# A two-layer streaming encoder on one core: the mean of squares a step earlier, two weight splits later, down-projection loads in another order, and output tokens ahead of the last tile

## The chip, the core and the metric

The kernel runs on one core of one Trainium2 chip. The metric is device time in microseconds. The core has five engines with queues of their own: TensorE (PE, matrix products into PSUM; PEld is its weight load), VectorE (DVE), ScalarE (ACT), GpSimd (POOL) and SyncE (SP, which here only issues DMAs). They meet through semaphores alone.

## What is computed

Two layers over 512 prompt tokens and 64 sample tokens (NT = 576, h is 1024 x 576). Each layer is a half-step SwiGLU, a token mixing with three kinds of heads, and a second half-step SwiGLU; at the end stands one RMSNorm.

```python
def ffn_half(x, g, wg, wu, wd):
    h = rmsnorm(x, g)
    return x + 0.5 * ((jax.nn.silu(h @ wg) * (h @ wu)) @ wd)

def layer(h, pos, cache, n1, w1g, w1u, w1d, nm, w_in, ...):
    h = ffn_half(h, n1, w1g, w1u, w1d)
    z = rmsnorm(h, nm) @ w_in
    m, st = token_mix(z, pos, ...)   # chunk MLP | sliding-window GQA | latent attention
    h = h + m @ w_out
    h = ffn_half(h, n2, w2g, w2u, w2d)
    return h, st
```

The norm's division is left out of the operands: the products use h times the gain, and 1/rms per token is applied to what comes out. So the mean of squares of h is needed only some time after the first products have begun.

## The kernel before

Everything stays transposed in SBUF: h is 8 tiles of 128 channels by 576 tokens. Every matrix operand is split into a high and a low fp32r part, and a product is three matmuls (high by high, high by low, low by high). ScalarE makes a high part (a copy), VectorE or GpSimd the low part (a subtraction), and TensorE uses both.

The program runs four FFN phases: phases 0 and 1 are the two FFNs of layer 0, 2 and 3 those of layer 1. Between phases 0 and 1, and between 2 and 3, lies a mixing. Each FFN is a gate/up part (L1623, L1665) and a down projection (L1759). Both multiply block matrices in a Strassen-like form. The down projection has seven stages in the order M2, M1, M7, M6, M5, M3, M4. Each has 3 groups of weight rows (n = 3 times the stage + g) and each group is split in two units (u, `unit_high` on ScalarE, `unit_low` on VectorE), for pairs of output tiles pp = 0 and 1. Split units lie in a ring of four buffers. Six stages go group by group; M4 goes tile by tile: for pp = 0 its units are 36 to 38, for pp = 1 units 39 to 41, and each pp has two tiles (pl = 0, 1) of 33 matmuls. VectorE empties the four tiles of M4 into h rows 4 to 7 (`tile_out_of`), and M3's sums into h rows 0 to 3 (`pair_out`), both for part of the tokens.

Weight blocks that a stage needs as sums or differences are made by GpSimd's DMAs that add into SBUF (L1003, the accumulates). The plain loads of the groups are on SP's queue (`group(n, ...)`): group 12 to 14 are for M5, 18 to 20 for M4.

At a seam to a mixing, ScalarE makes x_high (L1073) and VectorE x_low (L2057) of each tile of h as it comes, and, for the norm, ScalarE squares each tile (L1068, L1236) and VectorE adds the squares (L2063) into sq_sum. The step z:k (the first product of the mixing) starts when six x_lows are there. The step sumx multiplies sq_sum by a constant matrix (L1589); ScalarE's root, VectorE's reciprocal and scaled cosine and sine tables follow, then rot:k, which empties z:k's PSUM pair.

The mixing's order is written out by hand in PLAN: each word is a step of all engines, the number behind @ is the PSUM pair (0 to 3) that it fills, `w:` is ScalarE's high part of a weight slot, `d:` a load. Each engine takes its own part of every step in this order. TensorE's step waits until the pair's last user is emptied.

At the end of phase 3 come the last squares, the products of squares with a constant (L1997, sums per token) and the transposes of y (L1992, y_chunk), token tile by token tile; `early_tokens` does those of token tiles 0 and 1.

## Time and profile before

| | before |
|---|---|
| three runs, median (lowest, highest) | 2009.72 us (2008.13, 2011.73) |
| the profiled execution | 2011.73 us, span 2009.6 us |
| TensorE busy | 1980.3 us, 99% |
| VectorE busy | 1675.6 us, 83% |
| ScalarE busy | 1038.3 us, 52% |
| GpSimd busy | 438.7 us, 22% |
| mean granted TensorE clock | 0.994 |
| HBM read | 216.28 MB, 109 GB/s over the span |

A busy share is an average over the whole span. A timeline row gives the start, the duration, engine, line, operation, tiles, shapes and count, and in brackets how long the engine had been idle and who ended that. A window row gives what each engine was busy in a stretch, the granted clock of TensorE (1.00 is 2.4 GHz, 0.50 is 1.2 GHz), the busy share of the 16 DMA engines and what they moved. Times are counted from the start of the span.

### The profile page before, as it was taken

Reading aid. Unit: us, or ns where it says so; the run is one execution under the profiler, and the core shown is the slowest. Engines: PE = TensorE matmul, PEld = TensorE weight load, DVE = VectorE, ACT = ScalarE, POOL = GpSimd, SP = SyncE. Lnnn points to the kernel's source line nnn. Section 1 sums busy time; section 2 is a strip of 40 time slices with the busy share of each in tenths; the row PEclk is TensorE's granted clock in tenths of the full one; section 3 lists DMA queues with packets and bytes.
Section 4 is the critical chain, followed back from the end, with each engine's and each line's share of the span. In section 5 each row is a group of like instructions: output and inputs, shape, how many; then the busy total and the mean of one; then the engine's idle time right before and its main releaser. Section 6 shows DMA issues by size and latency. Waiting matters only on the chain.

```text
span 2009.6 us, 39883 instructions
## 1 busy us (share of the span) xinstructions
PE 1980.3 (99%) x14990; PEld 1924.3 (96%) x14990; DVE 1675.6 (83%) x2329; ACT 1038.3 (52%) x1779; POOL 438.7 (22%) x278
## 2 busy tenths in 40 slices
PE   9999999999999999999999999998999999999998
PEld 8999999999879999999999999998987899999997
DVE  7999998865667999998899999888467599999886
ACT  6544455564646444455564444555546464444554
POOL 1222212142021222212022221212321213222120
PEclk9999999999999999999999999999999999999998
DMA  4322269542122232369623232994221123232892
GB/s 137 99 90 92 95 207 197 125 118 68 35 56 84 85 104 83 99 195 192 157 85 105 84 96 94 245 217 92 80 61 45 55 72 105 84 104 83 231 225 68
DMA packets 215921, 228.55 MB, mean 114 GB/s; under 512 B 35712, under 2 KB 169088, under 8 KB 215808
## 3 DMA queue, kind: packets, MB, share of 16 engines
q1 hardware_dynamic: 184064, 171.68, 27.5%
q0 software_dynamic: 29632, 53.22, 15.0%
q10 hardware_dynamic: 2112, 2.10, 0.3%
q8 instruction: 77, 1.26, 0.3%
q14 instruction: 36, 0.29, 0.1%
HBM read 216.28 MB, written 3.62 MB: 109 GB/s over the span
## 4 chain that ended last, share of the span: by engine, by line
PE 87%; DVE 7%; ACT 3%; issue 2%; DMA 0%; DVEq 0%; SPq 0%; ACTq 0%
PE pair L1623 44%; PE pair L1759 22%; PE pair L1572 14%; PE pair L1913 1%; DVE t_parts L2236 1%; PE pair L1893 1%; PE pair L1904 1%; ACT square L1062 1%; PE pair L1899 1%; PE pair L1936 1%; PE pair L1921 1%; DVE t_parts L2530 1%; DVE x_low L2057 1%; DVE chunk_low L2525 0%; DVE rms L2592 0%
## 5 line engine op out<-in xcount | busy, mean ns | idle before, releaser
L1623 PE MATMUL pair<-t_parts,chunk_high 128*128 128x288 f32 x4480 | 893.8, 295 | 2.1 <-issue 1.6
L1623 PEld LDWEIGHTS pair<-t_parts,chunk_high 128*128 128x128 f32 x4480 | 718.9, 188 | 3.9 <-DVE chunk_low L2201 3.1
L1623 PE MATMUL pair<-t_parts,chunk_low 128*128 128x288 f32 x2240 | 661.1, 295 | 0.0
L1759 PE MATMUL pair<-down_operand,w_high 128*128 128x288 f32 x2112 | 421.7, 295 | 0.0
L1623 PEld LDWEIGHTS pair<-t_parts,chunk_low 128*128 128x128 f32 x2240 | 420.9, 188 | 0.0
L1107 ACT ACTIVATE chunk_high<-chunk_sum 128x512 fp32r<-128x512 f32 x320 | 199.4, 631 | 379.8 <-DVE chunk_sum L2189 185.8
L966 POOL TENSOR_TENSOR chunk_low<-set_raw,chunk_high 128x512 fp32r<-128x512 f32 x160 | 233.3, 1468 | 709.1 <-ACT chunk_high L1107 709.1
L1759 PEld LDWEIGHTS pair<-down_operand,w_high 128*128 128x128 f32 x2112 | 338.7, 188 | 0.0
L1759 PE MATMUL pair<-down_operand,w_low 128*128 128x288 f32 x1056 | 311.0, 295 | 0.0
L2201 DVE TENSOR_TENSOR chunk_low<-chunk_sum,chunk_high 128x512 fp32r<-128x512 f32 x320 | 207.1, 689 | 7.8
L1759 PEld LDWEIGHTS pair<-down_operand,w_low 128*128 128x128 f32 x1056 | 198.7, 188 | 0.0
L960 POOL TENSOR_TENSOR w_low<-raw,w_high 128x1024 fp32r<-128x1024 f32 (+1 forms) x46 | 114.0, 2484 | 350.8 <-ACT w_high L1055 350.7
L1107 ACT ACTIVATE chunk_high<-set_raw 128x512 fp32r<-128x512 f32 x240 | 145.4, 619 | 0.0
L1191 ACT ACTIVATE down_operand<-hidden 128x1152 fp32r<-128x1152 f32 (+1 forms) x72 | 78.1, 1085 | 113.9 <-PE pair L1759 83.3
L2101 DVE TENSOR_TENSOR down_operand<-hidden,down_operand 128x1152 fp32r<-128x1152 f32 (+1 forms) x72 | 90.4, 1255 | 46.8 <-ACT down_operand L1191 46.8
L2107 DVE TENSOR_TENSOR w_low<-down_block,w_high 128x1024 fp32r<-128x1024 f32 (+1 forms) x96 | 107.0, 1131 | 12.5 <-ACT w_high L1200 10.6
L1200 ACT ACTIVATE w_high<-down_block 128x1024 fp32r<-128x1024 f32 (+1 forms) x96 | 94.0, 983 | 41.3 <-PE pair L1759 20.4
L1572 PE MATMUL pair<-x_high,w_high 128*128 128x288 f32 x448 | 99.6, 304 | 6.1 <-DVE x_low L2057 6.1
L1126 ACT ACTIVATE outputs<-outputs 128x576 f32<-128x576 f32 x88 | 59.3, 687 | 87.5 <-DVE outputs L2270 87.4
L1003 POOL DMA_DIRECT2D down_block<-in_w_down_dram x36 | 46.5, 1292 | 260.0 <-DVE w_low L2107 238.6
L1572 PE MATMUL pair<-x_high,w_low 128*128 128x288 f32 x448 | 97.1, 299 | 0.0
L1572 PE MATMUL pair<-x_low,w_high 128*128 128x288 f32 x448 | 97.0, 299 | 0.0
(298 smaller groups left out, 3387.1 us busy)
## 6 DMA issues: line engine op xcount, KB each, us to landing
set_raw<-in_w_gate_dram SPq DMA_DIRECT2D x44, 1024.0 KB, 5.3
set_raw<-in_w_up_dram SPq DMA_DIRECT2D x43, 1024.0 KB, 5.3
...
```

The costliest lines, as they stand in the source:

```text
L960: nc.gpsimd.tensor_tensor(**low_of(s, slot_size(s))).then_inc(low_ready, 1)
L966: nc.gpsimd.tensor_tensor(out=cl[:, j], in0=set_raw[b][:, :, int(j == A12), 0:P], in1=ch[:, j].bitcast(F32), op=ALU.subtract).then_inc(low ...
L1107: nc.scalar.activation(ch[:, j], src, ACT.Copy).then_inc(chunk_high, 1)
L1126: nc.scalar.activation(g, g, ACT.Silu).then_inc(silu_done, 1)
L1191: nc.scalar.activation(parts_of(n)[0], hid[:, tiles, cols], ACT.Copy).then_inc(x_high, 1)
L1200: nc.scalar.activation(ring_part(wh, u), src, ACT.Copy).then_inc(w_high, 1)
L1572: mm = nc.tensor.matmul(ps[p][:, half, 0:HALF], w, x[:, half * HALF:(half + 1) * HALF], start=first and k == 0 and q == 0, stop=last and k ...
L1623: mm = nc.tensor.matmul(out, c[:, j, p, :], tr[p // 2][:, seat(p), x, t, :], start=p == 0 and n == 0, stop=p == KP - 1 and n == 2)
L1759: mm = nc.tensor.matmul(out, wt, x[:, k, :], start=g == 0 and k == 0 and i == 0, stop=g == GROUPS - 1 and k == GROUP_K[g] - 1 and i == 2)
L2101: nc.vector.tensor_tensor(low, hid[:, tiles, cols], high.bitcast(F32), ALU.subtract).then_inc(x_low, 1)
L2107: nc.vector.tensor_tensor(ring_part(wl, u), src, ring_part(wh, u).bitcast(F32), ALU.subtract).then_inc(w_low, 1)
L2201: nc.vector.tensor_tensor(cl[:, j], src, ch[:, j].bitcast(F32), ALU.subtract).then_inc(low_by_dve, 1)
```

## The change

1. In PLAN, sumx stands directly behind z:k, ahead of z:v; PSUM pairs 1 and 3 are exchanged from there on. 2. On SP, the loads of groups 12, 13 and 14 wait for the first accumulates (M7) to land; group 18 is no longer held until unit 27 is split. 3. On ScalarE, the high parts of units 40 and 41 come after the first tiles of the next step; the first tile's square goes to sq_tmp as the others do. 4. On VectorE, both pair_outs stand ahead of unit 39's low part, units 40 and 41 behind the first evictions, and the first square is added like the others. 5. On TensorE, the early tokens stand ahead of M4's last tile in phase 3.

```diff
-PLAN = """z:k@0 w:q0 d:q2 w:q1 d:q3 z:v@2 sumx@1 sw:k w:q2 d:va0 rot:k z:q0@3 tw@0 z:q1@2 ...
+PLAN = """z:k@0 w:q0 d:q2 sumx@1 w:q1 d:q3 sw:k z:v@2 w:q2 d:va0 rot:k z:q0@1 tw@0 z:q1@2 ...
...
@@ SP, down
+                lows_made(sp, ph, 6)
+                for signal in wz_added:
+                    sp.wait_ge(signal, 16 * (3 * ph + 1))
+                group(12, KH, second)
+                group(13, KH, second)
                 group(14, KH, second)
-                lows_made(sp, ph, 4)
-                group(12, KH, second)
-                lows_made(sp, ph, 6)
-                group(13, KH, second)
+                sp.wait_ge(prod_ready, (ph + 1) * KF)
+                used_units(sp, ph, 2)
+                group(18, 0, second)
                 lows_made(sp, ph, 28)
-                group(18, 0, second)
                 group(19, 0, second)
@@ ScalarE
                 unit_high(ph, 39)
-                unit_high(ph, 40)
...
-            def first_square(layer):
-                act.wait_ge(h_ready, updates(layer, 0) + 1)
-                act.wait_ge(cleared, 3 * layer + 1)
-                nc.scalar.activation(sq_sum[:, :], h[:, 0, :], ACT.Square).then_inc(sq_made, 1)
...
-                    if m == 1:
+                    if m == 2:
+                        unit_high(ph, 40)
                         unit_high(ph, 41)
                     absorb(m, count, layer * KD + G_MIX)
                     if m == 0:
-                        first_square(layer)
+                        down_square(layer, 0, 0)
...
(down to gate/up)
-                    if m == 0:
+                    if m == 3:
+                        unit_high(ph, 40)
                         unit_high(ph, 41)
@@ TensorE, down
                         if pl == 0:
                             mm.then_inc(tile_done, 1)
-                if between is not None:
-                    between()
+                            if pp and between is not None:
+                                between()
@@ VectorE, down
                 pair_out(ph, 0)
+                pair_out(ph, 1)
                 unit_low(ph, 39)
-                pair_out(ph, 1)
-                unit_low(ph, 40)
-                unit_low(ph, 41)
@@ VectorE, down to mixing
-                dve.sem_inc(sq_added, 1)
                 lows(0)
                 lows(1)
                 tile_out_of(ph, 0)
+                square_of(0)
+                unit_low(ph, 40)
                 lows(2)
+                unit_low(ph, 41)
                 lows(3)
@@ VectorE, end of phase 3
                             tile_out_of(ph, 0)
+                            unit_low(ph, 40)
+                            unit_low(ph, 41)
@@ VectorE, down to gate/up
                     elif m == 4:
+                        unit_low(ph, 40)
+                        unit_low(ph, 41)
                         tile_out_of(ph, 1)
```

TensorE, start of the mixing of layer 0. The first two rows are the last matmuls of z:k in the program before, then follow z:v and its end, sumx, and the first of z:q0.

```order
L1572 MATMUL pair<-x_high,w_low_55 128x288 x2
L1572 MATMUL pair<-x_high,w_high_52 128x288 [waits low_ready]
...
L1572 MATMUL pair<-x_high,w_low_56 128x288 x2
L1589 MATMUL pair<-sq_sum,mean_d 128x288 [waits sq_added]
L1589 MATMUL pair<-sq_sum,mean_d 128x288
L1572 MATMUL pair<-x_high,w_high_53 128x288 [waits low_ready]
```

The same place on TensorE in the changed program:

```order
L1573 MATMUL pair<-x_high,w_low_55 128x288 x2
L1590 MATMUL pair<-sq_sum,mean_d 128x288 [waits sq_added]
L1590 MATMUL pair<-sq_sum,mean_d 128x288
L1573 MATMUL pair<-x_high,w_high_52 128x288 [waits low_ready]
...
L1573 MATMUL pair<-x_high,w_low_56 128x288 x2
L1573 MATMUL pair<-x_high,w_high_53 128x288 [waits low_ready,act_step]
```

sumx, with its wait for all additions of squares, has moved from behind z:v (48 matmuls on w_high_52 and w_low_56) to ahead of it.

VectorE in phase 1, the end of a down projection before a gate/up, before the change. w_low_56, 57 and 58 are here units 39, 40 and 41; t_parts and b are the operand parts for the next gate/up, L2138 to L2144 are a pair_out, and L2155 and L2158 a tile_out.

```order
L2107 TENSOR_TENSOR w_low_56<-down_weights_82,w_high_52 128x1024 [waits down_high]
L2138 TENSOR_TENSOR down_u<-pair,down_u 128x576 [waits down_sum,down_used]
L2140 SCALAR_TENSOR_TENSOR down_u<-down_u,rms 128x576 [waits down_sum]
L2144 TENSOR_TENSOR h<-down_u,h 128x2x288 [waits c11_added,down_sum]
L2107 TENSOR_TENSOR w_low_57<-down_weights_80,w_high_53 128x1024 [waits down_high]
L2107 TENSOR_TENSOR w_low_58<-down_weights_83,w_high_54 128x768 [waits down_high]
L2530 SCALAR_TENSOR_TENSOR t_parts_63<-h,gains,t_parts_63 128x288 [waits down_low,down_x_low,t_high0]
```

The same place on VectorE in the changed program:

```order
L2145 TENSOR_TENSOR h<-down_u,h 128x2x288 [waits c11_added,down_sum]
L2108 TENSOR_TENSOR w_low_56<-down_weights_82,w_high_52 128x1024 [waits down_high]
L2535 SCALAR_TENSOR_TENSOR t_parts_63<-h,gains,t_parts_63 128x288 [waits down_low,down_x_low,t_high0]
L2535 SCALAR_TENSOR_TENSOR b_0_69<-h,gains,b_0_69 128x288 [waits b12_high]
L2535 SCALAR_TENSOR_TENSOR t_parts_63<-h,gains,t_parts_63 128x576 [waits t_high1]
L2156 SCALAR_TENSOR_TENSOR down_c_89<-pair,rms 128x288 [waits c22_added,c21_added,down_tile_done]
L2159 TENSOR_TENSOR h<-down_c_89,h 128x288 [waits down_sum]
L2535 SCALAR_TENSOR_TENSOR t_parts_63<-h,gains,t_parts_63 128x288 [waits t_high0]
L2535 SCALAR_TENSOR_TENSOR b_0_69<-h,gains,b_0_69 128x288 [waits b12_high]
L2108 TENSOR_TENSOR w_low_57<-down_weights_80,w_high_53 128x1024 [waits down_high]
L2108 TENSOR_TENSOR w_low_58<-down_weights_83,w_high_54 128x768 [waits down_high]
```

Between the low parts of unit 39 and unit 40 stood one pair_out; now seven instructions on h stand there.

TensorE at the end of phase 3 in the changed program; w_high_52 and w_low_56 are the first group of M4's last tile, y_in the output tokens:

```order
L1760 MATMUL pair<-hidden_parts,w_low_58 128x288
L1998 MATMUL pair<-mean_d,sq_sum 128x1 [waits sq_made,sq_added,h_ready]
L1998 MATMUL pair<-mean_d,sq_tmp 128x1
L1998 MATMUL pair<-mean_d,sq_sum 128x1
L1998 MATMUL pair<-mean_d,sq_tmp 128x1
L1993 MATMUL pair<-ident,y_in 128x128 [waits y_ready]
L1993 MATMUL pair<-ident,y_in 128x128 x15
L1760 MATMUL pair<-hidden_parts,w_high_52 128x288 x2
```

Before, these six rows of L1997 and L1992 stood behind the last L1759, 33 matmuls later.

## Rows read from the trace of the kernel before

**Rows 1.** The page, busy time of each engine over the span.

```profile
PE 1980.3 (99%) x14990; PEld 1924.3 (96%) x14990; DVE 1675.6 (83%) x2329; ACT 1038.3 (52%) x1779; POOL 438.7 (22%) x278
```

**Rows 2.** Waits of TensorE, whole span: us in total, times, longest.

```profile
PE pair L1572 <- DVE x_low L2057: 6.1, 3, 2.5
PE pair L1839 <- DVE kT L2641: 5.1, 2, 3.7
```

**Rows 3.** Timeline, TensorE, start of layer 0's mixing: start, us, what [idle before].

```profile
397.40 0.53 PE L1572 MATMUL pair<-x_high,w_high 128*128 128x288 f32 x2 [2.52 <-DVE x_low L2057]
...
411.61 1.13 PE L1589 MATMUL pair<-sq_sum,mean_d 128*128 128x288 f32 x4
...
420.71 0.66 PE L1839 MATMUL pair<-ident,w_s 128*128 128x128 f32 x4 [1.41 <-DVE kT L2641]
```

**Rows 4.** Timeline, TensorE, the same in layer 1.

```profile
1379.50 0.85 PE L1572 MATMUL pair<-x_high,w_high 128*128 128x288 f32 x2 [2.51 <-DVE x_low L2057]
...
1393.86 1.13 PE L1589 MATMUL pair<-sq_sum,mean_d 128*128 128x288 f32 x4
...
1405.11 1.11 PE L1839 MATMUL pair<-ident,w_s 128*128 128x128 f32 x4 [3.74 <-DVE kT L2641]
```

**Rows 5.** Timeline, VectorE: layer 0's last x_low and add, layer 1's last add.

```profile
403.45 0.82 DVE L2057 SCALAR_TENSOR_TENSOR x_low<-h,gains,x_high 128x576 fp32r<-128x576 f32 x1 [0.91 <-ACT x_high L1073]
...
409.21 0.76 DVE L2063 TENSOR_TENSOR sq_sum<-sq_sum,sq_tmp 128x576 f32<-128x576 f32 x1 [0.83 <-ACT sq_tmp L1068]
...
1391.02 0.76 DVE L2063 TENSOR_TENSOR sq_sum<-sq_sum,sq_tmp 128x576 f32<-128x576 f32 x1 [0.83 <-ACT sq_tmp L1068]
```

**Rows 6.** Windows: stretch, its us, busy of each engine, PEclk, DMA share, GB/s.

```profile
394.90:397.40 2.50, 0.00 (x1) 0.01 (x1) 2.47 (x5) 1.44 (x2) 0.24 (x1) 1.00 0.34 77
1380.00:1383.00 3.00, 3.00 (x15) 3.00 (x14) 2.87 (x5) 1.63 (x2) 1.07 (x1) 0.53 0.33 67
1405.10:1410.00 4.90, 4.89 (x21) 4.89 (x22) 1.71 (x3) 1.54 (x2) 2.12 (x1) 0.50 0.40 112
1998.00:2010.00 12.00, 6.13 (x29) 5.19 (x29) 3.29 (x7) 2.94 (x7) 0.00 (x0) 0.50 0.53 197
```

**Rows 7.** Window, matmuls of L1759 alone, M4 of phase 1.

```profile
984.85:1002.30 17.45, 17.45 (x134) 17.41 (x132) 1.00 0.20 63
```

**Rows 8.** Timeline, layer 0's seam to the mixing: VectorE, then GpSimd.

```profile
392.81 2.94 DVE L2063 TENSOR_TENSOR sq_sum<-sq_sum,sq_tmp 128x576 f32<-128x576 f32 x1
...
392.26 2.88 POOL L960 TENSOR_TENSOR w_low<-raw,w_high 128x1024 fp32r<-128x1024 f32 x1 [18.62 <-ACT w_high L1055]
```

**Rows 9.** Timeline, phase 1's M4: VectorE, then TensorE's first matmul behind M4.

```profile
989.08 1.22 DVE L2107 TENSOR_TENSOR w_low<-down_weights,w_high 128x1024 fp32r<-128x1024 f32 x1
...
992.52 2.22 DVE L2107 TENSOR_TENSOR w_low<-down_weights,w_high 128x1024 fp32r<-128x1024 f32 x2
...
996.25 0.45 DVE L2155 SCALAR_TENSOR_TENSOR down_c<-pair,rms 128x288 f32<-128x288 f32 x1
...
1002.33 0.30 PE L1665 MATMUL pair<-t_parts,chunk_high 128*128 128x288 f32 x1
```

**Rows 10.** Timeline, end of phase 3: TensorE, then ScalarE.

```profile
1991.87 0.35 PE L1997 MATMUL pair<-mean_d,sq_sum 128*128 128x1 f32 x2 [2.68 <-ACT sq_tmp L1268]
...
1996.27 1.73 PE L1992 MATMUL pair<-ident,y_in 128*128 128x128 f32 x7 [0.82 <-ACT root_tok L1547]
...
1991.28 0.78 ACT L1268 ACTIVATE sq_tmp<-h 128x288 f32<-128x288 f32 x2 [0.61 <-DVE sq_sum L2487]
```

**Rows 11.** Windows of phase 0's down projection, and ScalarE's first block of M6.

```profile
307.00:311.00 4.00, 4.00 (x33) 4.00 (x32) 3.90 (x4) 3.73 (x5) 1.06 (x1) 1.00 0.66 94
311.00:351.00 40.00, 40.00 (x303) 40.00 (x302) 32.51 (x31) 20.55 (x23) 11.67 (x9) 1.00 1.12 205
351.00:365.00 14.00, 14.00 (x107) 14.00 (x106) 12.75 (x13) 7.21 (x7) 1.28 (x1) 1.00 1.13 278
...
316.86 1.06 ACT L1200 ACTIVATE w_high<-down_block 128x1024 fp32r<-128x1024 f32 x1 [1.54 <-PE pair L1759]
```

More of the change, by code:

```diff
@@ L192 @@
 MLA_TILES = [1, 3, 4, 2, 0]
-PLAN = """z:k@0 w:q0 d:q2 w:q1 d:q3 z:v@2 sumx@1 sw:k w:q2 d:va0 rot:k z:q0@3 tw@0 z:q1@2 w:q3 d:va1 sw:q1 rot:q1 w:va0 d:u0
-tc@0 w:va1 d:u1 sw:q0 ex:0 rot:q0 z:q2@1 z:q3@0 sw:q2 tv@3 rot:q2 w:u0 d:ckv sw:q3 S:0@2 E:0 z:va0@1 rot:q3 z:va1@2
-w:u1 d:cq0 T:0@0 tva:0@1 S:1@3 S:2@0 E:1 tva:1@1 w:ckv d:cq1 z:u0@2 w:cq0 d:cq2 T:1@1 E:2 z:u1@3 w:cq1 d:kpe O:0@0
-O:1@1 w:cq2 d:qn a:0@2 a:1@0 T:2@1 z:ckv@2 w:kpe d:A0 S:3@0 S:4@1 E:3 z:cq0@2 T:3@0 sumkv@3 w:qn d:A1 E:4 z:cq1@2
@@ L197 @@
-O:2@1 w:A0 d:B0 S:5@3 z:cq2@2 T:4@1 E:5 z:kpe@0 d:in2 O:3@3 O:4@1 S:6@0 T:5@3 qn:0@1 E:6 sumq@3 S:7@2 rep@0 T:6@1 w:A1
-d:B1 tckv@3 qp@0 A:3@1 E:7 rkv@0 O:6@3 O:5@1 S:8@0 rot:qp@2 T:7@3 E:8 vc:0@1 kn:1@3 A:1@2 S:9@1 T:8@3 rot:kpe@2 E:9
-kn:0@0 vc:1@3 O:8@1 O:7@0 T:9@3 MS:0@2 ME:0 qn:1@0 A:4@3 w:B0 d:B2 MT:0@2 tk@1 MS:1@0 O:9@2 MO:0@1 ME:1 w:B1 d:B3
-MS:2@3 tkpe@1 A:5@0 MT:1@1 MS:3@2 ME:2 A:7@1 A:0@3 A:2@0 MT:2@1 B:0@3 ME:3 MO:2@1 w:B2 d:st d:C0 MO:1@2 MS:4@3 MT:3@0
-ME:4 B:2@2 MS:5@3 MT:4@0 ME:5 A:6@2 MS:6@0 MO:3@3 MT:5@1 MS:7@2 ME:6 MO:5@3 w:B3 d:C1 MO:4@1 B:1@0 MT:6@1 ME:7 B:3@3
@@ L202 @@
-MS:8@2 ex:1 MT:7@1 ME:8 B:5@0 MO:6@2 MO:7@1 MS:9@0 MT:8@2 ME:9 B:4@3 MT:9@0 w:C0 B:6@2 MO:8@3 MO:9@0 B:7@1 w:C1""".split()
+PLAN = """z:k@0 w:q0 d:q2 sumx@1 w:q1 d:q3 sw:k z:v@2 w:q2 d:va0 rot:k z:q0@1 tw@0 z:q1@2 w:q3 d:va1 sw:q1 rot:q1
+w:va0 d:u0 tc@0 w:va1 d:u1 sw:q0 ex:0 rot:q0 z:q2@3 z:q3@0 sw:q2 tv@1 rot:q2 w:u0 d:ckv sw:q3 S:0@2 E:0 z:va0@3 rot:q3
+z:va1@2 w:u1 d:cq0 T:0@0 tva:0@3 S:1@1 S:2@0 E:1 tva:1@3 w:ckv d:cq1 z:u0@2 w:cq0 d:cq2 T:1@3 E:2 z:u1@1 w:cq1 d:kpe
+O:0@0 O:1@3 w:cq2 d:qn a:0@2 a:1@0 T:2@3 z:ckv@2 w:kpe d:A0 S:3@0 S:4@3 E:3 z:cq0@2 T:3@0 sumkv@1 w:qn d:A1 E:4
@@ new lines @@
+z:cq1@2 O:2@3 w:A0 d:B0 S:5@1 z:cq2@2 T:4@3 E:5 z:kpe@0 d:in2 O:3@1 O:4@3 S:6@0 T:5@1 qn:0@3 E:6 sumq@1 S:7@2 rep@0
+T:6@3 w:A1 d:B1 tckv@1 qp@0 A:3@3 E:7 rkv@0 O:6@1 O:5@3 S:8@0 rot:qp@2 T:7@1 E:8 vc:0@3 kn:1@1 A:1@2 S:9@3 T:8@1
+rot:kpe@2 E:9 kn:0@0 vc:1@1 O:8@3 O:7@0 T:9@1 MS:0@2 ME:0 qn:1@0 A:4@1 w:B0 d:B2 MT:0@2 tk@3 MS:1@0 O:9@2 MO:0@3 ME:1
+w:B1 d:B3 MS:2@1 tkpe@3 A:5@0 MT:1@3 MS:3@2 ME:2 A:7@3 A:0@1 A:2@0 MT:2@3 B:0@1 ME:3 MO:2@3 w:B2 d:st d:C0 MO:1@2
+MS:4@1 MT:3@0 ME:4 B:2@2 MS:5@1 MT:4@0 ME:5 A:6@2 MS:6@0 MO:3@1 MT:5@3 MS:7@2 ME:6 MO:5@1 w:B3 d:C1 MO:4@3 B:1@0
@@ L203 @@
+MT:6@3 ME:7 B:3@1 MS:8@2 ex:1 MT:7@3 ME:8 B:5@0 MO:6@2 MO:7@3 MS:9@0 MT:8@2 ME:9 B:4@1 MT:9@0 w:C0 B:6@2 MO:8@1 MO:9@0
+B:7@3 w:C1""".split()
 MIX = [t.partition("@")[0] for t in PLAN]
@@ L1269, in down_to_gate_up @@
                     for m in range(4):
-                        if m == 1:
+                        if m == 2:
+                            unit_high(ph, 40)
                             unit_high(ph, 41)
@@ L1284, in room @@
                 def room(m):
-                    if m == 0:
+                    if m == 3:
+                        unit_high(ph, 40)
                         unit_high(ph, 41)
```

## The prediction

> **What bounds the kernel now.** Read the busy times first: TensorE works 1980.3 of 2009.6 us [rows 1]. Only TensorE's gaps, its clock, and work put into its queue can move the time. The list of waits by TensorE comes next: 6.1 us for x_low (parts of x for z:k), 5.1 us for kT [rows 2]; the list charges none to a down projection (L1759). So the edits to the down weights' loads have nothing to win on TensorE, and the edits at the seams have at most some 10 us. Then the timelines of those seams.
>
> Layer 0, down to mixing: TensorE stops 2.52 us before z:k (397.40, waiting for the sixth x_low), does z:k and z:v, the mean of squares (sumx) at 411.61, z:q0, and waits 1.41 us at tw (transposes of w_s, 420.71) until VectorE has emptied pair 0 with rot:k [rows 3]. Layer 1: 2.51 us before z:k, sumx at 1393.86, 3.74 us before tw at 1405.11 [rows 4]. The reader is to see that sumx never waits: z:v stands between z:k and it, and the last add into sq_sum starts at 409.21 and 1391.02 and takes 0.76 us [rows 5], so it is done at 409.97 and 1391.78, shortly before sumx.
>
> The granted clock: after layer 1's gap it is 0.53 in 1380 to 1383, and 0.50 in 1405.1 to 1410, the stretch behind the 3.74 us gap; over layer 0's 2.5 us gap it stays 1.00 [rows 6]. 0.50 is 1.2 GHz of 2.4: half of such a stretch is lost, 1.5 us and 2.45 us.
>
> A product costs this: the last stage of a down projection (M4) is 132 matmuls in 17.45 us [rows 7], 0.132 us each; 48 of them (one z step) are 6.35 us, 33 (one tile of M4) 4.36 us. sumx is 1.0 us [rows 3, 4].
>
> **The change, part by part.**
>
> *sumx ahead of z:v (plan), both layers.* The pairs 1 and 3 are exchanged with it; each step still finds its pair emptied by the same predecessor kind, so I cost that at nothing (it would cost a wait if an eviction came late; none is near). z:k's last k step starts when the eighth x_low is there: it began at 403.45 and took 0.82 [rows 5], so z:k's last six matmuls end at 404.3 + 0.8, about 405.2. Now sumx is next, and sq_sum isn't complete before 409.97. Behind the eighth x_low four adds remain, each with ScalarE's square ahead of it over one buffer; they end 5.7 us behind it (404.27 to 409.97), and nothing in the change shortens them. TensorE stands still 4.9 us with its queue behind it. Then sumx 1.0, z:v and z:q0 12.7: tw at 410.1 + 13.7 = 423.8 against 420.71, **+3.1 us**. The wait at tw is gone: the chain from sumx to rot:k's first step took from 411.61 to 420.7, some 9 us, and now has 13.7. Layer 1: sumx at 1391.9, tw at 1405.6 against 1405.11, +0.5.
>
> *Its clock.* A 4.9 us gap is longer than both gaps that were followed by 1.2 GHz. Bounds 0 and 2.45 us per layer; I take 2.0, near the row behind the 3.74 us gap. In layer 0 it is new: **+2.0**. In layer 1 it replaces the 2.45 lost behind tw: 0.5 + 2.0 - 2.45 = **+0.05**.
>
> *Squares of tile 0 into sq_tmp and one more add on VectorE (layer seams).* VectorE works 2.47 of the 2.50 us in which TensorE waits for z:k's parts [rows 6]: its queue sets z:k and the squares alike. The add puts 0.76 into it. What stretches this queue is GpSimd: the add at 392.81 takes 2.94 us instead of 0.76 beside GpSimd's first split of w_in at 392.26 [rows 8]. That split waits for ScalarE's half, which stands behind square 1 and comes some 2.5 us earlier now; it meets another VectorE instruction, once again. The whole queue up to the last add then moves by -2.2 (if nothing is hit) to +3.0 (a second hit and the add); the nearest row, one hit at the same length, leaves the add less VectorE's small idles, a few tenths. I take +0.1, already in the 410.1 above.
>
> *Both pair_out ahead of unit 39, units 40 and 41 behind the first evictions.* M4 reads units 39, 40, 41 from the start of its second half, 8.7 us before its end, 1.6 us apart (12 matmuls of its first tile each). In phase 1 (layer 0's second FFN) M4 ends at 1002.33, its second half starts at 993.6, unit 40 is needed at 995.2, 41 at 996.8. Before, VectorE split unit 39 at 989.08 and had 40 and 41 at 994.7 [rows 9]; between 39's split (1.15 to the next start) and 992.52 lies pair_out 1, 2.3 us. Now pair_out 1 runs from 989.1 to 991.4, unit 39 to 992.55, in time; then the parts of tiles 0 and 1 (1.6, as from 994.7 to 996.25), tile_out 0.9, the parts of tile 2 0.8: 995.85; unit 40 until 997.0. ScalarE's halves of 40 and 41 now stand behind its parts of four tiles; pair_out 1's h is there 1.1 us earlier, so I count them in time. TensorE stands **1.9 us** at unit 40; unit 41 (0.9 more, 997.9) is needed at 996.8 + 1.9. Behind it TensorE runs without a gap into the next gate/up, so nothing gives it back. Bounds 0.5 (splits ahead of the parts) and 3.6 (with 1.7 us of slow clock). In phases 0 and 2 a stall like it (some 1.7) lies before the late x_lows and costs nothing of its own: TensorE waited there anyway; the cover is the 2.5 us wait, and behind it the one for sumx.
>
> *Early tokens ahead of M4's last tile (phase 3).* They need square 7, which ScalarE began at 1991.28 (the first of the two in that row), and TensorE had finished M4 2.68 us before 1991.87 [rows 10]. VectorE's row of y parts and squares reaches tile 1 at the same time as before (the moved splits take the time that pair_out gave back), so the data are not earlier. TensorE reaches them at 1986.7 (4.4 us earlier, plus a stall of 2.0 at unit 40), waits until 1991.9, does them in 3.6 us (1991.87 to 1996.27 less the 0.82 it waits there), and only then the last tile, 4.36 us: at best that ends at 1999.9. The next step, y tile 2, started at 1996.27. If the clock is low over all of it: 4.8 + 8.7, 2005.4. What comes behind took 13.3 us to the end at half clock [rows 6]; at full clock 2 us less, an estimate: some 35 short matmuls at 0.25 us (1.73 for 7 in the last row of TensorE) would save 4, and half of them lie beside other waits. Bounds 1999.9 - 1996.3 - 2 = +1.6 and +9.1; with a tile partly at half clock (2001.6) **+3.5**.
>
> *Loads of the down weights later, group 18 earlier.* Groups 12, 13, 14 and 18, 3.9 MB, leave the opening of the down projection and start when the M7 accumulates have landed, near 307.5: the 16 engines are 0.66 busy there and 1.12 from 311 to 351 with accumulates at 205 GB/s [rows 11]. The fastest row with loads, 278 GB/s, makes 14 us of them. ScalarE picks up M6's first block at 316.86, and TensorE starts M6 at 324.8 (M4's end at 394.9 less four stages of 17.5). M6's first accumulate (1 MB, 5.1 us at 205 GB/s) starts near 308.5 and lands near 314; sharing half and half it lands at 319, and behind all loads at 326 at the latest. With 2.4 us for its two splits it is late from 322. I take 0, by the 8 us between pick-up and use; bounds 0 and 4 per phase, 16 in all, the upper one for a queue that gives the loads everything. Queued behind SP's new wait are only those groups and later loads; behind POOL's wait for group 12 the M5 and M3 adds, wanted a stage later.
>
> The Trainium skill, "DMA: Bandwidth & Descriptors", section "Queues, rings and completion order", says that each DMA engine takes turns between the queues that have work, a packet of descriptors at a time. By it M6's first accumulate keeps about half of the engines and the term is 0; if instead the loads went first the sum would be up to 16 us higher. No row of before has loads and weight accumulates at full strength together.
>
> Sum: 3.1 + 2.0 + 0.05 + 1.9 + 3.5 = 10.5 us. The profiled execution took 2011.73 us (span 2009.6 and 2.1 around it), which is the slowest of three; against it 2022.2, against the median of 2009.72 **2020.2 us**.
>
> **Rivals.**
> A. The clock holds, or falls only where it did. Layer 0 +3.1, layer 1 +0.5 - 2.45, phase 1 +1.9, tail +1.6: +4.7, 2014.4. For it: 2.52 us in layer 0 went without a fall; against: layer 1's equal gap and the longer ones had it.
> B. The moved loads make M6 or M5 late, 2 us in each of four phases: 2028. For: the engines are full from 311 on. Against: 8 us lie between pick-up and use, and the gap in the accumulates at 307 takes part of the loads.
> C. Faster: the squares finish with z:k. If the new order lets VectorE's chain miss both GpSimd splits (2.2 us here and as much at the next), and ScalarE's squares run alongside, sq_sum is complete by 405.2; then tw comes at 418.9 (-1.8) and in layer 1 at 1400.9 with no slow stretch (-6.7). With phase 1 and the tail: -3.1, 2006.6. It decides when the last add ends 3 us or more earlier in both layers. Against: the four adds behind the eighth x_low remain.
>
> **Chances.** Forecast 0.6, A 0.22, B 0.08, C 0.07, and 0.03 for sums that cancel. A measurement of this kernel tells 0.2%, 4 us, from no change. Slower 0.9, same 0.03, faster 0.07. The range reaches A's time below and stops short of B: 2014 to 2027.
>
> **What would show it.** Right: L1589 in layer 0 with a wait of 4 to 5 us for sq_sum, none left at tw; a gap of about 2 us inside L1759 in phase 1; the early tokens' matmuls waiting some 5 us before the last 33 L1759, clock near 0.5 behind both. Wrong: the last add before 406; L1759 without gaps; waits of L1759 for DMA; a run under 2006.

## The result, and the profile after

The changed kernel takes 2045.98 us (median of four, 2043.95 to 2048.14) against 2008.93 us for the kernel before on the same chip (2007.61 to 2011.73): ratio 1.0182, 95% interval 1.0165 to 1.0200, or +37.1 us by the medians (36.6 by the ratio). The prediction said slower, 2020.2 us, range 2014 to 2027. The direction is right, the size is not: 26 us more were lost than forecast.

The profiled execution took 2049.47 us, its span is 2047.4 us. The page's busy line, which answers to [rows 1]:

```profile
PE 1990.4 (97%) x14990; PEld 1933.0 (94%) x14990; DVE 1678.5 (82%) x2331; ACT 1038.5 (51%) x1779; POOL 435.5 (21%) x278
```

TensorE runs the same 14990 matmuls, but is busy 10.1 us longer: some of them ran at half clock. The other 28 us of the span are gaps. The list of TensorE's waits names them (total us, times, longest), in the place of [rows 2]:

```profile
PE pair L1760 <- DVE down_operand L2102: 16.6, 5, 4.2
PE pair L1590 <- DVE sq_sum L2064: 9.0, 2, 4.7
PE pair L1760 <- DVE w_low L2108: 6.9, 4, 2.1
PE pair L1573 <- DVE x_low L2058: 3.9, 4, 1.1
PE pair L1976 <- DMA x_tok<-in_x_sample_dram: 3.5, 1, 3.5
PE pair L1998 <- ACT sq_tmp L1267: 3.3, 1, 3.3
```

Rows two, three and six are forecast steps: sumx, units 40 and 41, the tokens. The first and largest is not. Down projections (L1759, now L1760) waited for nobody before; now they wait five times for an operand part, 16.6 us. "DVE" is only the last hand: follow the wait back. First the timelines of phase 0 around 343 us, TensorE, VectorE, ScalarE and GpSimd:

```profile
346.94 0.85 PE L1760 MATMUL pair<-down_operand,w_high 128*128 128x288 f32 x2 [4.20 <-DVE down_operand L2102]
...
343.12 1.23 DVE L2108 TENSOR_TENSOR w_low<-down_weights,w_high 128x1024 fp32r<-128x1024 f32 x1 [6.41 <-ACT w_high L1204]
344.26 1.35 DVE L2090 TENSOR_TENSOR hidden<-hidden 128x1152 f32<-128x1152 f32 x1
345.53 1.35 DVE L2102 TENSOR_TENSOR down_operand<-hidden,down_operand 128x1152 fp32r<-128x1152 f32 x1
...
342.03 1.06 ACT L1204 ACTIVATE w_high<-down_weights 128x1024 fp32r<-128x1024 f32 x1 [6.44 <-DMA down_weights<-in_w_down_dram]
343.00 1.15 ACT L1195 ACTIVATE down_operand<-hidden 128x1152 fp32r<-128x1152 f32 x1
...
320.47 1.31 POOL L1007 DMA_DIRECT2D down_weights<-in_w_down_dram  x1 [1.64 <-DMA down_weights<-in_w_down_dram]
328.96 1.28 POOL L1007 DMA_DIRECT2D down_weights<-in_w_down_dram  x1 [7.19 <-DMA down_weights<-in_w_down_dram]
334.95 1.26 POOL L1007 DMA_DIRECT2D down_weights<-in_w_down_dram  x1 [4.71 <-DMA down_weights<-in_w_down_dram]
```

TensorE waits for VectorE's operand part, VectorE for ScalarE, and ScalarE stood idle 6.44 us for the accumulate into M5's first group. Call the start of ScalarE's high part of a block its pick-up: from the pick-up at 342.03 to TensorE's restart at 346.94 are 4.91 us. The kernel before, ScalarE and GpSimd, and TensorE's first matmul of M5:

```profile
334.47 1.05 ACT L1200 ACTIVATE w_high<-down_weights 128x1024 fp32r<-128x1024 f32 x1
...
317.86 4.46 POOL L1003 DMA_DIRECT2D down_weights<-in_w_down_dram  x3
...
342.13 0.42 PE L1759 MATMUL pair<-down_operand,w_high 128*128 128x288 f32 x2
```

There ScalarE took the block at 334.47 with no wait at all, and GpSimd issued M5's three accumulates in a row.

Four of the five waits, 4.20, 4.03, 3.29 and 3.62 us, stand at the start of M5 in the phases 0 to 3. The fifth stands a stage earlier, at the start of M6 of phase 2, where ScalarE waited for M6's own first block (ScalarE, then TensorE):

```profile
1324.74 1.06 ACT L1204 ACTIVATE w_high<-down_block 128x1024 fp32r<-128x1024 f32 x1 [6.23 <-DMA down_block<-in_w_down_dram]
...
1329.35 0.53 PE L1760 MATMUL pair<-down_operand,w_high 128*128 128x288 f32 x2 [1.44 <-DVE down_operand L2102]
```

In phase 0 M6's first block was in time. What the DMA engines did from 307 on, where [rows 11] stood (windows: stretch, its us, busy of each engine, clock, DMA share, GB/s), and the queues from 309.5 to 341:

```profile
307.00:311.00 4.00, 4.00 (x32) 4.00 (x31) 3.90 (x4) 3.27 (x5) 1.31 (x1) 1.00 0.60 90
311.00:331.00 20.00, 20.00 (x152) 20.00 (x151) 14.80 (x14) 8.91 (x10) 5.13 (x4) 1.00 1.09 257
331.00:341.00 10.00, 10.00 (x78) 10.00 (x77) 5.01 (x5) 3.46 (x4) 6.05 (x5) 1.00 1.10 261
341.00:351.00 10.00, 5.80 (x34) 5.57 (x33) 7.54 (x8) 6.12 (x6) 0.50 (x1) 0.83 1.13 208
...
q0 software_dynamic: 2030, 4.03, 70.4%
q1 hardware_dynamic: 1962, 3.91, 37.6%
```

q0 is GpSimd's queue (accumulates), q1 SP's (loads); the columns are packets, MB and share of the engines. In these 31.5 us both queues got nearly the same number of packets and bytes: 4.03 MB of accumulates, 0.128 MB per us, where [rows 11] had 205 GB/s, 0.205. The total is higher, 257 GB/s, but the accumulates alone have a due time.

The forecast steps, in the trace after. TensorE in layer 0 (sumx, then tw, which no longer waits), the last add, phase 1's unit 40, layer 1's sumx, and the first early token; then three windows:

```profile
416.45 2.29 PE L1590 MATMUL pair<-sq_sum,mean_d 128*128 128x288 f32 x4 [4.65 <-DVE sq_sum L2064]
...
432.52 0.60 PE L1840 MATMUL pair<-ident,w_s 128*128 128x128 f32 x4
...
415.63 0.76 DVE L2064 TENSOR_TENSOR sq_sum<-sq_sum,sq_tmp 128x576 f32<-128x576 f32 x1 [0.82 <-ACT sq_tmp L1072]
...
1016.01 0.53 PE L1760 MATMUL pair<-hidden_parts,w_high 128*128 128x288 f32 x2 [2.10 <-DVE w_low L2108]
...
1419.74 2.29 PE L1590 MATMUL pair<-sq_sum,mean_d 128*128 128x288 f32 x4 [4.36 <-DVE sq_sum L2064]
...
2027.10 0.56 PE L1998 MATMUL pair<-mean_d,sq_sum 128*128 128x1 f32 x2 [3.27 <-ACT sq_tmp L1267]
...
346.70:350.10 3.40, 3.16 (x13) 3.16 (x14) 3.06 (x4) 2.83 (x3) 0.00 (x0) 0.50 1.13 207
415.00:421.80 6.80, 5.35 (x18) 4.78 (x19) 2.94 (x2) 5.79 (x7) 3.61 (x2) 0.50 0.56 135
2026.10:2032.90 6.80, 5.80 (x27) 5.83 (x28) 4.85 (x13) 4.31 (x8) 0.00 (x0) 0.50 0.00 0
```

The gaps at M5, at sumx and in the tail end in stretches at a granted clock of 0.50, which is 1.2 GHz of 2.4 and outlasts the gap (the gap before 1016.01 has none: 1.00 from 1016.0 to 1019.4). That makes a gap dearer than its own length.

With the start of the same matmul in both traces one gets the loss place by place (after minus before, us):

| from, to | lost |
|---|---|
| start to phase 0's down projection | 0.4 |
| phase 0, 1, 2, 3: start of the down projection to start of M4 | 5.9, 6.8, 6.7, 6.5 |
| layer 0: M4 to the next gate/up (unit 40, sumx, clock) | 5.4 |
| phase 1: M4 to the next gate/up (unit 40) | 2.4 |
| layer 1: M4 to the next gate/up | 1.0 |
| phase 3: M4 to the end (unit 40, tokens) | 2.5 |

That is 25.9 us in the down projections ahead of M4, where the prediction had zero, and some 11.7 elsewhere, where it had 10.5.

The last row needs a caution, as every comparison with this one trace of before does. From M4's last matmul to the end it takes 20.4 us, the last 12 at 0.50 [rows 6]. Of the nine traces of other kernels below that have this end in the old order, loads only and sumx mid take 20.4 us too, six take 18.4, and extra loads 19.4 with a wait 1.0 us longer. No wait, one of the six:

```profile
1996.50:2006.90 10.40, 3.95 (x32) 3.20 (x30) 4.00 (x8) 3.24 (x8) 0.00 (x0) 0.81 0.63 228
```

Against such an end the last row would be 4.5, not 2.5 us.

### The profile page after: what moved, and what is told of

The parts are those of the page before. It is cut to its first block, busy times and chain, and to the rows that moved or that the text cites. A ratio compares the mean times of both kernels' runs of the same rounds, so it can differ in the third digit from the quotient of the medians.

```text
span 2047.4 us, 39891 instructions
## 1 busy us (share of the span) xinstructions
PE 1990.4 (97%) x14990; PEld 1933.0 (94%) x14990; DVE 1678.5 (82%) x2331; ACT 1038.5 (51%) x1779; POOL 435.5 (21%) x278
## 3 DMA queue, kind: packets, MB, share of 16 engines
HBM read 216.28 MB, written 3.62 MB: 107 GB/s over the span
## 4 chain that ended last, share of the span: by engine, by line
PE 78%; DVE 8%; DMA 8%; ACT 3%; issue 3%; DVEq 0%; SPq 0%; POOL 0%; ACTq 0%; POOLq 0%
PE pair L1624 43%; PE pair L1760 14%; PE pair L1573 14%; DMA down_weights<-in_w_down_dram 6%; PE pair L1914 1%; DMA down_block<-in_w_down_dram 1%; DVE t_parts L2237 1%; PE pair L1894 1%; DVE w_low L2108 1%; PE pair L1905 1%; ACT square L1066 1%; PE pair L1900 1%; DVE x_low L2058 1%; PE pair L1937 1%; PE pair L1922 1%
## 5 line engine op out<-in xcount | busy, mean ns | idle before, releaser
L1760 PE MATMUL pair<-down_operand,w_high 128*128 128x288 f32 x2112 | 429.5, 299 | 16.6 <-DVE down_operand L2102 16.6
L1760 PEld LDWEIGHTS pair<-down_operand,w_high 128*128 128x128 f32 x2112 | 344.9, 191 | 17.8 <-DVE down_operand L2102 17.8
L1760 PE MATMUL pair<-down_operand,w_low 128*128 128x288 f32 x1056 | 314.3, 298 | 0.0
L1760 PEld LDWEIGHTS pair<-down_operand,w_low 128*128 128x128 f32 x1056 | 202.1, 191 | 0.0
L2108 DVE TENSOR_TENSOR w_low<-down_block,w_high 128x1024 fp32r<-128x1024 f32 (+1 forms) x96 | 106.9, 1131 | 20.9 <-ACT w_high L1204 19.4
L2108 DVE TENSOR_TENSOR w_low<-down_weights,w_high 128x1024 fp32r<-128x1024 f32 (+1 forms) x68 | 76.3, 1125 | 25.9 <-ACT w_high L1204 25.8
```

The costliest lines, as they stand in the source:

```text
L1760: mm = nc.tensor.matmul(out, wt, x[:, k, :], start=g == 0 and k == 0 and i == 0, stop=g == GROUPS - 1 and k == GROUP_K[g] - 1 and i == 2)
L2108: nc.vector.tensor_tensor(ring_part(wl, u), src, ring_part(wh, u).bitcast(F32), ALU.subtract).then_inc(w_low, 1)
```

## The experiments

The theory (L): groups 12, 13, 14 and 18, now issued when M7's accumulates have landed, share the DMA engines with M6's and M5's accumulates and make M5's weights late. Its rival (S): the seams and their slow clock cost the 37 us, and the waits at M5 would be there without the moved loads. Within L two mechanisms stayed apart: the bytes beside the accumulates, or M5's accumulates starting late because GpSimd's queue waits for groups 12 to 14. Times in us behind a plus are the ratio's, where nothing else is said.

**Loads undone** and **loads only** take one edit, SP's block, away and alone:

```diff
-                group(14, KH, second)
-                lows_made(sp, ph, 4)
-                group(12, KH, second)
                 lows_made(sp, ph, 6)
+                for signal in wz_added:
+                    sp.wait_ge(signal, 16 * (3 * ph + 1))
+                group(12, KH, second)
                 group(13, KH, second)
+                group(14, KH, second)
+                sp.wait_ge(prod_ready, (ph + 1) * KF)
+                used_units(sp, ph, 2)
+                group(18, 0, second)
                 lows_made(sp, ph, 28)
-                group(18, 0, second)
```

> The changed kernel, but the loads of the down weights (groups 12, 13, 14 and 18) stand where they stood before. Theory L (the delayed loads share the DMA engines with the accumulates and make M6's and M5's blocks late in every phase, some 26 of the 37 us): about 2020 us, and TensorE without a gap at the start of M5. Theory S (the seams, sumx, units 40 and 41 and the tokens with their slow clock are what costs): about 2040 us. Theory X (both only together): under 2012.

Measured: 2023.09 us, ratio to before 1.0064 (1.0051 to 1.0078), +12.6 us against the 2010.52 of before beside it. No wait at M5 in the list; those at sumx (9.0) and w_low (6.9) are unchanged. That is 3 us above L's number: the other edits cost 2 us more than the forecast's 10.5. The two traces don't show these 2 us, they end 10.6 us apart: 2.0 us are the slow end of before's.

> The kernel before, with nothing changed but the order and the waits of the loads of groups 12, 13, 14 and 18. Theory L: about 2035 us (+26), a gap of 3 to 4 us at the start of M5 in all four phases, followed by a stretch at the lower clock. Theory S: under 2015 us.

Measured: 2036.14 us, 1.0122 (1.0107 to 1.0138), +24.5. Theory S falls. TensorE, ScalarE and GpSimd at M5 of phase 0:

```profile
346.03 0.62 PE L1762 MATMUL pair<-down_operand,w_high 128*128 128x288 f32 x2 [3.91 <-DVE down_operand L2104]
...
341.12 1.06 ACT L1203 ACTIVATE w_high<-down_weights 128x1024 fp32r<-128x1024 f32 x1 [6.39 <-DMA down_weights<-in_w_down_dram]
...
320.67 1.31 POOL L1006 DMA_DIRECT2D down_weights<-in_w_down_dram  x1 [2.46 <-DMA down_weights<-in_w_down_dram]
```

The same picture as after; from pick-up to restart again 4.91 us.

**Group 18 first** moves it ahead of groups 12 to 14 in loads only:

```diff
+                sp.wait_ge(prod_ready, (ph + 1) * KF)
+                used_units(sp, ph, 2)
+                group(18, 0, second)
                 group(12, KH, second)
                 group(13, KH, second)
                 group(14, KH, second)
-                sp.wait_ge(prod_ready, (ph + 1) * KF)
-                used_units(sp, ph, 2)
-                group(18, 0, second)
```

> loads_only with group 18 at the head of the four loads instead of behind them: as many bytes beside the accumulates, but groups 12 to 14, for which M5's accumulates wait in GpSimd's queue, land some 4 to 8 us later. Theory bytes (the accumulates' queue never runs empty, so only the share of the engines counts): 2034 to 2037 us, as loads_only. Theory landing (M5's accumulates come late because groups 12 to 14 land late): a gap of 6 us or more at M5 in each phase, 2045 us or more.

Measured: 2034.34 us, 1.0132 (1.0117 to 1.0148), as loads only within the intervals.

```profile
346.11 0.53 PE L1762 MATMUL pair<-down_operand,w_high 128*128 128x288 f32 x2 [3.99 <-DVE down_operand L2104]
...
341.20 1.06 ACT L1203 ACTIVATE w_high<-down_weights 128x1024 fp32r<-128x1024 f32 x1 [6.51 <-DMA down_weights<-in_w_down_dram]
...
327.80 1.31 POOL L1006 DMA_DIRECT2D down_weights<-in_w_down_dram  x1 [9.60 <-DMA down_weights<-in_w_down_dram]
```

GpSimd issues M5's first accumulate 7.1 us later than in loads only, and ScalarE gets the block 0.08 us later. So the wait in GpSimd's queue costs nothing: M6's accumulates, issued before, are still being worked off, and only how fast that queue empties counts. Bytes, not landing. What the bytes share, the engines' turns or something else on the way into SBUF, these runs don't separate.

**Group 18 in place** keeps it behind unit 27 (so 2.9 instead of 3.9 MB lie beside the accumulates), and **group 18 early** moves it alone:

```diff
@@ group 18 in place, against loads only
-                sp.wait_ge(prod_ready, (ph + 1) * KF)
-                used_units(sp, ph, 2)
-                group(18, 0, second)
                 lows_made(sp, ph, 28)
+                group(18, 0, second)
@@ group 18 early, against before
                 group(13, KH, second)
+                for signal in wz_added:
+                    sp.wait_ge(signal, 16 * (3 * ph + 1))
+                sp.wait_ge(prod_ready, (ph + 1) * KF)
+                used_units(sp, ph, 2)
+                group(18, 0, second)
                 lows_made(sp, ph, 28)
-                group(18, 0, second)
```

> loads_only with group 18 back behind the split of unit 27, so that only groups 12, 13 and 14 (2.9 of the 3.9 MB) run beside the accumulates. Theory bytes (the gap grows with all that is loaded beside them): 2.9/3.9 of +26, about 2028 us. Theory landing (only the landing of 12 to 14 counts, which group 18 stands behind): 2034 to 2036 us, as loads_only. Theory threshold (M5's slack eats most of the rest): under 2022.

Measured: 2016.52 us, 1.0040 (1.0024 to 1.0056), +8.0 us: the threshold theory's number. ScalarE and TensorE:

```profile
339.32 1.06 ACT L1201 ACTIVATE w_high<-down_weights 128x1024 fp32r<-128x1024 f32 x1 [3.56 <-DMA down_weights<-in_w_down_dram]
...
344.23 0.53 PE L1760 MATMUL pair<-down_operand,w_high 128*128 128x288 f32 x2 [1.26 <-DVE down_operand L2102]
```

> The kernel before with only group 18 (1 MB) put behind the landing of M7's accumulates; groups 12 to 14 stay early. Theory slack (M5 can be late by some us before TensorE stands, and 1 MB takes less than that): within 0.1% of before, 2008 to 2011 us. Theory proportion (each MB costs 24.6/3.9 us): +6, 2015 us.

Measured: 2010.72 us, 1.0003 (0.9993 to 1.0012): no change. The two together (0 and 8.0) don't make loads only (24.5), which is what slack looks like. In group 18 in place pick-up to restart are 4.91 us too (339.32 to 344.23). TensorE starts M5 at 342.13 in before, so a block picked up until 337.2 is free: before had 334.47, 2.7 us of slack. 1 MB fits into it, 2.9 MB overrun it by 1.3 us in phase 0 (to 1.7 in phase 2), 3.9 MB by 4. Behind the four short gaps of group 18 in place the clock stayed at 1.00; behind those of 3.3 to 4.2 us in the changed kernel it fell, which makes the loss more than the lateness.

**Extra loads** leaves the kernel's own loads alone and adds as many bytes at the new time:

```diff
                 group(13, KH, second)
+                for signal in wz_added:
+                    sp.wait_ge(signal, 16 * (3 * ph + 1))
+                sp.wait_ge(prod_ready, (ph + 1) * KF)
+                used_units(sp, ph, 2)
+                for n in (12, 13, 14, 18):
+                    rows = GROUP_K[n % GROUPS]
+                    if n > 12:
+                        sp.wait_ge(extra_in, 64 * ph + 16 * (3 if n == 18 else n - 12))
+                    stand_alone(sp)
+                    sp.dma_start(wd[3][:, 0:rows, :], rows_of(4 * (n % GROUPS), rows, second)).then_inc(extra_in, 16)
                 lows_made(sp, ph, 28)
+                sp.wait_ge(extra_in, 64 * (ph + 1))
                 group(18, 0, second)
```

> The kernel before with its own loads where they were, and four more loads of the same 3.9 MB in all, whose data nobody uses, issued one after the other into the free fourth weight buffer once M7's accumulates have landed. They tell sharing from dependency: M5's accumulates wait for no late load here, but share the engines with as many bytes. Theory sharing: M6 and M5 late as in loads_only, 2030 to 2036 us. Theory dependency (M5's accumulates start late in the queue of GpSimd, because groups 12 to 14 land late): under 2014 us. Half and half: about 2022.

Measured: 2018.84 us, 1.0054 (1.0037 to 1.0071), +10.8; neither number. ScalarE and GpSimd:

```profile
337.44 1.06 ACT L1212 ACTIVATE w_high<-down_weights 128x1024 fp32r<-128x1024 f32 x1 [2.24 <-DMA down_weights<-in_w_down_dram]
...
318.50 4.46 POOL L1015 DMA_DIRECT2D down_weights<-in_w_down_dram  x3
```

The block came 3.0 us later than before, 2.3 counted from the start of the down projection, which lies 0.6 later in this trace: just inside the slack. TensorE has no gap of half a microsecond or more at M5 in any phase. Taken alone this would speak for dependency, but group 18 first excludes that. Here each load waits for the landing of the one before, and between two loads the accumulates have the engines to themselves: by 345 us 2.9 of the 3.9 MB are through, where loads only has all 3.9. What it costs lies later, where group 18 stands behind the extra loads: phase 3 has a gap of 1.10 us inside M4 and the wait for the last square grew from 2.68 [rows 10] to 3.66 us. Its profiled execution is 5.2 us above that of before. It lies 1.9 us under its own median, and before's 2.6 above the median beside it (2009.11), 2.0 of them the slow end: together 9.7, the distance of the medians. The ratio's 10.8 has bounds of 7.4 and 14.3. As a test of sharing at full strength the run is inconclusive.

**No wait** is loads only without the three waits for M7's accumulates:

```diff
-                for signal in wz_added:
-                    sp.wait_ge(signal, 16 * (3 * ph + 1))
                 group(12, KH, second)
```

> loads_only with the new order of the groups kept (12, 13, 14, 18 behind the split of unit 6), but without the wait for M7's accumulates. Theory wait (the wait puts the loads on top of M6's and M5's accumulates): 2009 to 2013 us, no gap at M5. Theory order (it is group 18 early, or 14 no longer first): 2025 us or more.

Measured: 2009.06 us, 0.9995 (0.9986 to 1.0005). The same loads in the same new order, group 18 early with them, cost nothing when they run ahead of M6's accumulates (SP issues the first of them at 284.21 in phase 0, and at 308.63 in loads only). The wait alone makes the 25 us.

**Sumx only**, **seam only** and **tokens only** each take one of the other edits: the plan's text alone; ScalarE's and VectorE's lines alone (units 40 and 41, pair_out, square 0); `between()` alone.

```diff
@@ sumx only
-PLAN = """z:k@0 w:q0 d:q2 w:q1 d:q3 z:v@2 sumx@1 sw:k ...
+PLAN = """z:k@0 w:q0 d:q2 sumx@1 w:q1 d:q3 sw:k z:v@2 ...
@@ tokens only
-                if between is not None:
-                    between()
+                            if pp and between is not None:
+                                between()
```

> The kernel before with only the plan changed (sumx directly behind z:k). By the prediction's step +3.1 in layer 0, +2.0 of clock there, +0.05 in layer 1: about 2014 us, with a gap of 4 to 5 us at sumx in both layers and none at tw. If the stall is given back later in the mixing: within 1 us of the kernel before. If it costs more than predicted (clock lost in both layers): 2016 us or more.

Measured: 2016.71 us, 1.0036 (1.0024 to 1.0048), +7.2: more than the 2014 expected. Layer 0 and layer 1, TensorE at sumx, and the windows from there:

```profile
410.44 2.29 PE L1590 MATMUL pair<-sq_sum,mean_d 128*128 128x288 f32 x4 [4.44 <-DVE sq_sum L2064]
...
1398.04 2.29 PE L1590 MATMUL pair<-sq_sum,mean_d 128*128 128x288 f32 x4 [4.26 <-DVE sq_sum L2064]
...
409.30:416.10 6.80, 5.66 (x19) 5.09 (x20) 3.25 (x2) 5.79 (x8) 3.92 (x2) 0.50 0.47 111
1395.70:1402.50 6.80, 4.46 (x14) 3.89 (x15) 2.75 (x3) 5.02 (x6) 2.71 (x2) 0.50 0.73 176
```

In the trace layer 0 loses 5.8 us up to the next gate/up, layer 1 0.5, where the forecast had 5.1 and 0.05 with the clock in them. Nothing is given back later in the mixing. The trace ends only 4.7 us behind before's, as its end is 2.0 us shorter.

> The kernel before with only the seam parts changed on ScalarE and VectorE: units 40 and 41 split behind the first tiles of the next step, both pair_out ahead of unit 39, square 0 through sq_tmp. The prediction's step: +1.9 in the FFN seam between the layers, nothing at the seams to the mixings, some +1 to +2 at the end: 2011 to 2013 us, with gaps of 1.4 to 2.1 us at unit 40 in all four phases. If every stall counts in full: 2015 us or more. If all are covered: 2009 us.

Measured: 2011.83 us, 1.0010 (1.0001 to 1.0019), +2.0. In the trace: phase 1 loses 4.0 us at its end and has 3.4 left after the next gate/up; both seams to a mixing lose under 0.2 us (the wait for x_low shrank from 2.5 to 0.9 us behind a gap of 1.4 at unit 40). The trace ends only 0.3 us behind before's, because layer 1's mixing is 1.4 us shorter there (clock 1.00 in the first 6 us behind M4, 0.72 in before) and the stretch from the last M4 on 2.0. Phase 1's gap and what stands behind it:

```profile
997.74 0.54 PE L1756 MATMUL pair<-hidden_parts,w_high 128*128 128x288 f32 x2 [2.11 <-DVE w_low L2104]
...
998.40:1001.80 3.40, 3.40 (x17) 3.40 (x16) 3.37 (x7) 0.78 (x1) 0.00 (x0) 0.50 0.00 0
```

> The kernel before with only the early output tokens put ahead of M4's last tile. The prediction's step +3.5 (bounds 1.6 and 9.1): about 2013 us, a wait of some 6 to 7 us for square 7 ahead of the last 33 matmuls of M4, clock 0.5 behind it. What the runs leave for it (loads_undone less sumx_only less seam_only): +5, about 2015 us. If what follows hides it: 2010.

Measured: 2012.91 us, 1.0020 (1.0012 to 1.0029), +4.0.

```profile
1990.66 0.56 PE L1997 MATMUL pair<-mean_d,sq_sum 128*128 128x1 f32 x2 [7.02 <-ACT sq_tmp L1268]
...
1985.80:1996.00 10.20, 5.34 (x25) 5.37 (x26) 7.64 (x20) 5.22 (x10) 0.00 (x0) 0.50 0.00 0
```

The square comes when it came before [rows 10]; TensorE waits 7.02 us for it instead of 2.68, 4.3 more, and has the last tile still to do. The last M4 and the end lose 2.3 us against before's trace and 4.3 against sumx only's, whose end is not slow; the ratio says 4.0. The four parts, 24.5 + 7.2 + 2.0 + 4.0, make 37.7 against the whole's 36.6 by its ratio: within the intervals the edits add up.

**Sumx mid** asks whether the wait at tw, which the change meant to remove, can be had without the stall. On TensorE alone sumx goes into z:v, ahead of its seventh k step:

```diff
-                    if step not in PAIRS:
+                    if step not in PAIRS or step == "sumx":
...
+                            if step == "z:v":
+                                def before(k):
+                                    if k == 6:
+                                        pe.wait_ge(sq_added, 2 * KD * layer + (KD + 1))
+                                        mean_of(sq_sum, psum_pair("sumx")).then_inc(pe_step, 1)
                             mm = product(p, x_tiles(s), before=before)
```

> The kernel before with sumx's two matmuls put inside z:v, ahead of its seventh k step, where the last add into sq_sum has just ended (no stall there, and 1.1 to 1.6 us earlier than before). If the chain from sumx to rot:k is what tw waits for: the waits at tw shrink from 1.4 and 3.7 us to 0.3 and 2, 2006 to 2007 us. If the chain doesn't start earlier (ScalarE's table load is in its way until 412.4): no change, 2009 us. If the squares are later than sumx's new place: a stall there and 2010 us or more.

Measured: 2006.31 us, 0.9989 (0.9980 to 0.9998), 3.0 us under before by the medians, 2.2 by the ratio. The waits at tw went from 1.41 and 3.74 us [rows 3, 4] to 1.22 and 0.72. Layer 1 behaved as the chain theory says and better. In layer 0 the chain started only 0.4 us earlier: ScalarE had its high parts until 410.8 and its table load until 412.1, and took the root at 412.13.

**Sumx mid 2** adds:

```diff
-z:k@0 w:q0 d:q2 w:q1 d:q3 z:v@2 sumx@1 sw:k
+z:k@0 w:q0 d:q2 z:v@2 sumx@1 w:q1 d:q3 sw:k
@@ VectorE: out of sumx, into tw
+                        dve.wait_ge(mix_in, layer * N_MIX_IN + MIX_IN_FIRST)
+                        emit(nc.vector.tensor_scalar(neg_sink[:, :], sinks[:, :], -1.0, None, ALU.mult), names[1])
+                        emit(nc.vector.memset(roots[:, :], 1.0), names[2])
```

> sumx_mid, and the chain behind it cleared: ScalarE takes the root ahead of the high part of q1, and VectorE's two small operations on sinks and roots (2.3 us in layer 1 beside a split of GpSimd) go from ahead of rot:k to behind tw. Theory chain: no wait at tw in either layer, -1.4 and -3.7 us, and -1.7 where layer 1's slow stretch goes with it: 2002 to 2005 us. If the new wait is z:q1 or q2's high part: 2007 us or more.

Measured: 2003.84 us, 0.9972 (0.9961 to 0.9983): 5.6 us faster than before and, by the ratios, 42 us faster than the changed kernel, the best of all. Its waits at tw, and a new one on VectorE:

```profile
421.85 0.66 PE L1844 MATMUL pair<-ident,w_s 128*128 128x128 f32 x4 [1.18 <-DVE kT L2644]
...
1402.59 0.66 PE L1844 MATMUL pair<-ident,w_s 128*128 128x128 f32 x4 [0.23 <-DVE kT L2644]
...
418.78 0.76 DVE L2600 TENSOR_TENSOR cos<-cos,rms 128x576 f32<-128x576 f32 x1 [1.38 <-DMA sinks<-in_swa_sink_dram]
```

"No wait in either layer" missed in layer 0: with the chain earlier, VectorE's cos reaches a wait that had been covered, for the last of the mixing's small constants, which SP issues one behind the other. It costs about the 1.18 us that are left there.

## Why the prediction was wrong

*What bounds the kernel.* Right as a fact about before, and the root of the miss: "the list charges none to a down projection (L1759). So the edits to the down weights' loads have nothing to win on TensorE". Nothing to win is not nothing to lose. Before, M5 had 2.7 us of slack that no list of waits shows.

*Loads of the down weights later: the step that failed.* The term was "I take 0, by the 8 us between pick-up and use; bounds 0 and 4 per phase", and it measured 5.9, 6.8, 6.7 and 6.5, 25.9 us. Three things went wrong in it.
- It priced one transfer, M6's first accumulate, and set M5's aside as "wanted a stage later". But accumulates go through one queue in order. M6's three blocks and M5's first are 3.9 MB; at the 205 GB/s of [rows 11] they take 19 us. At half of the working's own 278 GB/s it is 28 us, from 309.5 to 337.8, already past the 337.2 up to which a pick-up is free; at the measured 0.128 MB per us it is 31 us, to 340, and ScalarE picked up at 342.03 (the last 2 us of it are not explained by this sum). The lateness is a backlog that grows from block to block, and is largest at the last block with loads beside it.
- It set the pick-up (8 us before use) as the slack at M6. Even there it missed once: M6 of phase 2 stood 1.44 us for its own first block; why phase 2 alone stays open. And it did not look for M5's slack, which is 2.7 us: pick-up 334.47, 4.91 us from pick-up to TensorE, due at 342.13.
- It called each phase's upper bound 4 us. That left out the half clock behind the gap and the further blocks of M5: in phase 0 the gap is 4.20 us, and 5.9 are lost until M4; all four phases lost more than the bound.

The Trainium skill, "DMA: Bandwidth & Descriptors", section "Queues, rings and completion order", says that an engine takes turns between the queues with work, a packet of descriptors at a time. The trace agrees: 2030 packets of the one queue to 1962 of the other, and 0.128 to 0.124 MB per us. The rule was cited for a term of zero. It held; applied to the whole queue and not to its first transfer, a half share makes M5's first block land past 337.2 in the sum above. The size, 25.9 us in four phases, comes from the measured rate and the clock behind the gaps. Rival B had the mechanism ("The moved loads make M6 or M5 late, 2 us in each of four phases") at a third of the size and a chance of 0.08.

*sumx ahead of z:v.* Right in mechanism, and near in size. Stall 4.65 us (4.9 said), the last add unmoved by the change, tw without a wait. Layer 0 lost 5.4 us here and 5.8 alone, with the clock (5.1 said).

*Its clock.* Right in layer 0: 0.50 from 415.0 to 421.8. Layer 1 lost 1.0 in the whole change and 0.5 in sumx only instead of 0.05.

*Squares of tile 0, the extra add.* 0.1 said; too small to be seen: the mixing seams of seam only moved by under 0.2 us.

*Units 40 and 41.* A gap of 2.10 us where 1.9 was said, 2.4 lost in the whole change; 3.4 to 4.0 in seam only, where the clock fell behind the gap (0.50 from 998.4). That case was the bound of 3.6, a little too low. That gaps at unit 40 in phases 0 and 2 are covered by the wait for x_low was right.

*Early tokens.* +3.5 said, 4.0 measured alone. The said number has a slip: 2001.6 less 1996.3 less 2 is 3.3. The wait before the last tile is 7.02 us there, 4.8 in loads undone and 3.27 in the whole change, where TensorE comes later: unit 40's gap and slow clock lie ahead of it.

*Sum.* Without the failed term the forecast stood at 10.5, and loads undone, which is exactly that kernel, measured 12.6 by the medians and 10.6 in the traces, against the slow end of before's. That the traces meet 10.5 so closely is in part luck: layer 0 lost 5.6 (5.15 said), phase 1 2.5 (1.9), layer 1 0.8 (0.05) and phase 3 2.2 (3.5), and too little at one place made up for too much at another.
